# Partition sums of a modulation matrix-vector product: VectorE block transposes and four folding products per round in place of twelve one-column products

## Chip, cores and metric

One core of one Trainium2 chip. The metric is the device time of the kernel in microseconds (us), the median of several runs.

## What is computed

One layer of an encoder trunk in fp32, on 1024 prompt tokens and 512 sample tokens that share the weights, model width 1024:

```
mod = silu(c) @ ada_w + ada_b                      # 1024 x 9216, for c_prompt and c_sample
sh1, sc1, g1, sh2, sc2, g2, sh3, sc3, g3 = split(mod, 9)
x += 0.5 * g1 * swiglu1(modulate(rmsnorm(x), sh1, sc1))
x += g2 * mixing(modulate(rmsnorm(x), sh2, sc2))   # windowed attention and latent attention
x += 0.5 * g3 * swiglu2(modulate(rmsnorm(x), sh3, sc3))
x  = rmsnorm(x)
swiglu(h) = (silu(h @ wg) * (h @ wu)) @ wd         # inner width 2816
```

The change concerns the first line: how `silu(c) @ ada_w` is summed for the six last ninths of `mod` (48 column blocks of 128, each for two vectors c).

## The kernel before

`x` is held transposed, features on partitions (8 blocks of 128) and tokens in the free dimension (3 chunks of 512). Every fp32 product is split into high and low parts and done in three passes (`three_pass`, L457 to L460).

The first SwiGLU (f = 0) and the second (f = 1) run in 11 rounds each (`ffn_rounds`). A round handles two tiles of 128 of the inner width. On TensorE (`ffn_pe`, L474) it is twelve gate-up steps, numbered n * 3 + c with n = 0 to 3 (gate and up of the first tile, gate and up of the second) and chunk c = 0 to 2, of 8 * 3 = 24 matmuls each, and then the down stage, 24 outputs of 2 * 3 = 6 matmuls. ScalarE makes the high parts of the weights (`ffn_split_hi`, L425) and the SiLU, GpSimd the low parts (`ffn_split_lo`, L452), VectorE the product of gate and up and its low part (L594, L596) and the accumulation into x (L608). SyncE issues all loads in the order of `ffn_loads`.

Rounds 1 to 8 of the first SwiGLU carry, beside this, the 48 column blocks of `ada_w`, six a round (units r = 0 to 5). A unit has these parts:

- SyncE loads 1024 x 128 weights in four pieces of 128 KB into a ring of three (`ada_load`, L387 to L393). Each piece waits until VectorE has used the one three before it.
- VectorE (`ada_sum`, L427 to L444) multiplies the eight blocks of 128 rows by silu(c), one scalar per partition, and accumulates them into `ada_acc`, for both vectors c: 2 TENSOR_SCALAR (L441) and 14 SCALAR_TENSOR_TENSOR (L443) of 128x128. A wait on `ada_chain` stands between one k and the next.
- TensorE (`ada_reduce`, L464 to L472) sums `ada_acc` over the partitions with two matmuls against a column of ones, one for each vector c. These stand behind gate-up steps 1, 3, 4, 7, 8 and 9 (`ADA_AT`, L62), and each waits for VectorE's unit.
- VectorE (`ada_mods`, L572 to L580) adds the bias, once per round, after the first up product of the second tile; TensorE's down stage waits for that (L502), as its outputs use the same PSUM bank.

On VectorE's queue units 0 to 2 stand ahead of the three products L594/L596 of the first tile, units 3 to 5 between these and the three products of the second tile:

```
for t in range(2):
    for r in range(3 * t, 3 * t + 3) if ada else ():
        ada_sum(dve, it, r)
    for c in range(NCH):
        ...
```

The second SwiGLU's rounds are the same without the units.

Of the kernel before, what the change touches and what calls it, by code (L numbers as in the profile page):

```python
# [13 lines left out]
F32 = mybir.dt.float32  # L14
F32R = mybir.dt.float32r
BF16 = mybir.dt.bfloat16
ALU = mybir.AluOpType
ACT = mybir.ActivationFunctionType
AX_X = mybir.AxisListType.X

P = 128
D = 1024
KD = D // P
# [34 lines left out]
AR = 3  # L58
ADA_FIRST = 3 * KD
ADA_ITS = 8  # L60
ADA_PER = (NJ - ADA_FIRST) // ADA_ITS
ADA_AT = (1, 3, 4, 7, 8, 9)  # L62


def build(nc, io):

    with ExitStack() as ctx:
# [25 lines left out]
        def placed(offset, items):  # L93

            with ExitStack() as e:
                if offset:
                    e.enter_context(nc.sbuf_tensor(f"pad_{items[0][0]}", [P, offset // 4], F32))
                return [e.enter_context(nc.sbuf_tensor(name, shape, dt)) for name, shape, dt in items]
# [95 lines left out]

        x_sqm, = placed(HW + 37888, [("x_sqm", [P, 2, 2, TOK], F32)])
        x_sqw = placed(HW, [("x_sqw0", [P, 2, CH], F32)]) + placed(HW + 12288, [("x_sqw1", [P, 2, CH], F32)])
        x_sqa, = placed(HW + 34816, [("x_sqa", [P, CH], F32)])

        scr_sw = nc.dram_tensor("scr_sw", (NT, P, 2, 5 * P), F32, kind="Internal").ap()
# [184 lines left out]
        def ada_unit(it, r):  # L384
            return it * ADA_PER + (r - ADA_PER)

        def ada_load(sp, it, r):  # L387

            for q in range(KD // 2):
                i = r * (KD // 2) + q  # L390
                sp.wait_ge(ada_chain, ada_unit(it, r) * KD + (2 * q - 2 * AR + 2 + 2 * AR))
                src = ada_src[:, 2 * q:2 * q + 2, bass.ds((ada_unit(it, r) + ADA_FIRST) * P, P)]
                sp.dma_start(ada_r[:, i % AR, :, :], src).then_inc(ada_r_landed[i % AR], 16)  # L393

# [31 lines left out]

        def ada_sum(dve, it, r):  # L427

            a = r % 2
            dve.wait_ge(ada_red, ada_unit(it, r) + 1)  # L430
            for k in range(KD):
                i = r * (KD // 2) + k // 2
                if k % 2 == 0:
                    dve.wait_ge(ada_r_landed[i % AR], it * (ADA_PER * (KD // 2) // AR * 16) +
                                 (i // AR + 1 - ADA_PER * (KD // 2) // AR) * 16)
                if k > 0:
                    dve.wait_ge(ada_chain, ada_unit(it, r) * KD + (k + 2 * AR))
                for s in range(2):
                    acc_, w, c = ada_acc[:, a, s, :], ada_r[:, i % AR, k % 2, :], silu_c[:, k, s:s + 1]
                    if k == 0:  # L440
                        mm = dve.tensor_scalar(acc_, w, c, None, ALU.mult)  # L441
                    else:
                        mm = dve.scalar_tensor_tensor(out=acc_, in0=w, scalar=c, in1=acc_, op0=ALU.mult, op1=ALU.add)  # L443
                mm.then_inc(ada_chain, 1)  # L444

        def ffn_split_lo(pool, f):
            base = f * PER_FFN
# [13 lines left out]

        def ada_reduce(pe, it, r):  # L464

            if r == 0:
                pe.wait_ge(acc_done, it * (NCH * KD) + DS)
            pe.wait_ge(ada_chain, ada_unit(it, r) * KD + (KD + 2 * AR))
            for s in range(2):
                mm = pe.matmul(PS[:, 6, 2 * r + s:2 * r + s + 1], ada_acc[:, r % 2, s, :], ones[:, 0:1],  # L470
                               start=True, stop=True)
            mm.then_inc(ada_red, 1)  # L472

        def ffn_pe(pe, f):  # L474

            def body(it, ada):
                for n, c in gu_order(f, it):
                    t, role = n // 2, n % 2
                    pe.wait_ge(w_ready, it * UNITS + (f * PER_FFN + n + 1 + RS))
                    if n == 0:  # L480
                        pe.wait_ge(h_ready, (f * NCH + c + 2) * KD)

                    pe.wait_ge((silu_done, hid_ready)[role], it * 6 + (f * FT * NCH + t * NCH + c + 1))
                    if first_round(f, it) and (n, c) == (1, 1):
                        pe.wait_ge(ada_kept, 6)
                    for k in range(KD):
                        col = slice(c * CH, (c + 1) * CH)
                        w = slice(k * P, (k + 1) * P)
                        mm = three_pass(pe, PS[:, 3 * role + c, :], W_hi[:, n % WS, w], W_lo[:, n % WS, w],
                                        H_hi[:, k, col], H_lo[:, k, col], k == 0, k == KD - 1)  # L490
                    mm.then_inc(ffn_steps, 1)
                    if first_round(f, it) and (n, c) == (1, NCH - 1):
                        ada_turn(pe, 4)
                        ada_turn(pe, 5)
                    if ada and n * NCH + c in ADA_AT:
                        ada_reduce(pe, it, ADA_AT.index(n * NCH + c))
                    if f == 1 and isinstance(it, int) and it == 0 and (n, c) == (0, 0):
                        sums_pe(pe, 2, NCH - 1, 1)
                for t in range(2):
                    pe.wait_ge(w_ready, it * UNITS + (f * PER_FFN + 5 + t + RS))  # L500
                if ada:
                    pe.wait_ge(ada_mod_kept, it)  # L502
                for c in range(NCH):

                    pe.wait_ge(hid_ready, it * 6 + (f * FT * NCH + NCH + c + 1 + 3))
                    for m in range(KD):
                        i = c * KD + m

                        pe.wait_ge(acc_done, it * (NCH * KD) + (f * NPAIR * NCH * KD + i + 1))
                        for t in range(2):  # L510
                            w = slice(m * P, (m + 1) * P)
                            col = slice(c * CH, (c + 1) * CH)
                            mm = three_pass(pe, PS[:, 6 + i % DS, :], W_hi[:, 1 + t, w], W_lo[:, 1 + t, w],
                                            hid_hi[:, t, col], hid_lo[:, t, col], t == 0, t == 1)
                        mm.then_inc(ffn_steps, 1)
                        if f == 0 and last_round(it) and c > 0 and m in (3, 6):
                            sums_pe(pe, 1, c - 1, m // 6)
                        if f == 1 and last_round(it) and c > 0 and m % 2 == 1:
                            y_turn(pe, (c - 1) * TPC + m // 2)
                if f == 0 and last_round(it):  # L520
                    sums_pe(pe, 1, NCH - 1, 0)
                if f == 1 and last_round(it):
                    for j in range(TPC):
                        y_turn(pe, (NCH - 1) * TPC + j)

            ffn_rounds(pe, f, body)
# [44 lines left out]

        def ada_mods(dve, it):  # L572

            dve.wait_ge(ada_red, it * ADA_PER + 2)
            out = PS[:, 6, 0:2 * ADA_PER].rearrange("p (j s) -> p j s", s=2)
            for c in range(NCH):
                mm = dve.tensor_tensor(mod[:, bass.ds(it * ADA_PER + (ADA_FIRST - ADA_PER), ADA_PER), c],
                                       out[:, :, int(c * CH >= S_PROMPT)],
                                       par[:, bass.ds(it * ADA_PER + (ADA_FIRST - ADA_PER), ADA_PER)], ALU.add)
            mm.then_inc(ada_mod_kept, 1)  # L580
# [233 lines left out]
        def start_pe(pe):  # L814
            pe.sem_inc(x_turned, 2)
            pe.sem_inc(sq_used, 2)
            pe.sem_inc(ffn_steps, STEPS)
            pe.sem_inc(ada_red, 2)
            pe.wait_ge(rows_landed, 16 * len(row_plan))
            pe.wait_ge(consts_landed, 16)  # L820
            pe.transpose(PS[:, 4, 0:NROW], rows[0:NROW, :], ident[0:NROW, 0:NROW]).then_inc(par_psum, 1)
            x_turn(pe, 0)
            x_turn(pe, 1)
            sums_pe(pe, 0, 0)
            x_turn(pe, 2)
            pe.wait_ge(silu_ready, 1)
            ada_block(pe, 0)
            sums_pe(pe, 0, 1)
            ada_block(pe, 1)
            ada_turn(pe, 0)  # L830
            sums_pe(pe, 0, 2)
            for b in range(2, 6):
                ada_block(pe, b)
                if b < 4:
                    ada_turn(pe, b - 1)
                if b == 3:
                    ada_turn(pe, b)
# [51 lines left out]

        def start_dve(dve):  # L890
            dve.sem_inc(x_kept_v, 2)
            dve.sem_inc(ada_chain, 2 * AR)
            dve.sem_inc(prod_done, 3)
            dve.sem_inc(h_ready, KD)
            dve.sem_inc(hid_ready, 3)
# [30 lines left out]
        def first_gates(dve):  # L926
# [8 lines left out]
            mm = dve.tensor_scalar(hgate[:, 0, :, :], mod[:, G1 * KD:(G1 + 1) * KD, :], 0.5, None, ALU.mult)  # L935
            mm.then_inc(gate_ready, 1)
            dve.wait_ge(gate_ready, 1)

        def mix_weight_loads(sp):

# [1191 lines left out]
```

## Time and profile before

| | |
|---|---|
| median of 3 runs | 3251.19 us (3247.79 to 3257.03) |
| the profiled execution | 3253.1 us, span 3251.3 us |
| busy | TensorE 96%, VectorE 45%, ScalarE 29%, GpSimd 25% of the span |
| mean granted TensorE clock | 0.985 |

The span reaches from the first to the last instruction; the execution's own time is 1.8 us more. Busy times are in us, durations of one instruction in ns or us as named. A matmul's record is longer than the distance to the next one's start, since successive matmuls overlap; the distance of starts is what one costs. An fp32 matmul that is not split by hand leaves two records, two passes. A group marked x14 in a timeline is 14 records merged, with the time from the first one's start to the last one's end.

### The profile page before, as it was taken

What the parts mean: (1) busy time and instruction counts of PE and PEld (TensorE: products, weight loads), DVE (VectorE), ACT (ScalarE), POOL (GpSimd) and SP (SyncE); (2) the same over time, 40 slices, a digit from 0 to 9 for tenths busy, and PEclk for the clock granted to TensorE, in tenths of its full rate; (3) what the DMA queues carried; (4) which work ended last, traced back from release to release, by engine and by line L of the source; (5) the groups of instructions that cost most, each with busy time, mean ns of one, the idle gap of its engine ahead of it and who ended that gap; (6) DMA issues with size and microseconds to landing.
All of it is one profiled execution on the core that took longest, in us unless ns stands there. A gap on an engine that the chain in (4) does not pass through costs nothing.

```text
span 3251.3 us, 40519 instructions
## 1 busy us (share of the span) xinstructions
PE 3126.5 (96%) x14241; PEld 2481.7 (76%) x14241; DVE 1472.6 (45%) x2524; ACT 943.0 (29%) x1649; POOL 815.6 (25%) x543
## 2 busy tenths in 40 slices
PE   7999999999999998997889999999999999999998
PEld 2688888888888877885556666878888888888887
DVE  2566666666662245886453332352222232322234
ACT  3311111111111135775657775331111111111112
POOL 1111011111111143333546666521111111111110
PEclk9999999999999999998999999999999999999999
DMA  7112122121221123557412224311101111011102
GB/s 247 40 52 62 53 77 66 53 62 52 77 66 33 33 79 106 147 146 173 114 46 70 58 77 140 97 59 33 33 26 39 32 32 32 26 32 34 35 29 84
DMA packets 282856, 223.59 MB, mean 69 GB/s; under 512 B 17180, under 2 KB 254095, under 8 KB 282767
## 3 DMA queue, kind: packets, MB, share of 16 engines
q1 hardware_dynamic: 282766, 222.41, 23.3%
q8 instruction: 55, 0.90, 0.1%
q14 instruction: 35, 0.28, 0.0%
HBM read 176.91 MB, written 45.45 MB: 68 GB/s over the span
## 4 chain that ended last, share of the span: by engine, by line
PE 43%; POOL 8%; issue 6%; DVE 3%; ACT 1%; DMA 0%; DVEq 0%; POOLq 0%; ACTq 0%
PE PS L458 13%; PE PS L459 13%; PE PS L460 13%; POOL XT_r L1760 7%; PE PS L1467 0%; PE PS L695 0%; PE PS L1504 0%; DVE XT L608 0%; PE PS L1505 0%; DVE PS L594 0%; ACT z_sb L1038 0%; PE PS L1531 0%; PE PS L1532 0%; DVE kT_st L1216 0%; PE PS L1533 0%
## 5 line engine op out<-in xcount | busy, mean ns | idle before, releaser
L458 PE MATMUL PS<-H_hi,W_hi 128*128 128x512 f32 x2304 | 906.1, 393 | 7.7 <-POOL W_lo L1895 4.1
L460 PE MATMUL PS<-H_hi,W_lo 128*128 128x512 f32 x2304 | 898.6, 390 | 0.0
L459 PE MATMUL PS<-H_lo,W_hi 128*128 128x512 f32 x2304 | 898.0, 390 | 0.0
L452 POOL TENSOR_TENSOR W_lo<-raw,W_hi 128x1024 fp32r<-128x1024 f32 x132 | 317.0, 2408 | 1828.7 <-ACT W_hi L425 1828.7
L608 DVE SCALAR_TENSOR_TENSOR XT<-PS,mod,XT 128x512 f32<-128x512 f32 x528 | 395.2, 750 | 304.9 <-PE PS L460 304.7
L458 PEld LDWEIGHTS PS<-H_hi,W_hi 128*128 128x128 f32 x2304 | 433.6, 188 | 99.3 <-issue 10.8
L460 PEld LDWEIGHTS PS<-H_hi,W_lo 128*128 128x128 f32 x2304 | 433.2, 188 | 91.9
L459 PEld LDWEIGHTS PS<-H_lo,W_hi 128*128 128x128 f32 x2304 | 433.6, 188 | 90.1 <-issue 1.4
L425 ACT ACTIVATE W_hi<-raw 128x1024 fp32r<-128x1024 f32 x132 | 137.3, 1056 | 1224.9 <-PE PS L460 1224.4
L594 DVE TENSOR_TENSOR PS<-hid_g,PS 128x512 f32<-128x512 f32 x132 | 91.8, 695 | 823.7 <-PE PS L460 812.7
L458 PE MATMUL PS<-hid_hi,W_hi 128*128 128x512 f32 x1056 | 416.4, 394 | 6.8 <-DVE XT L608 5.3
L459 PE MATMUL PS<-hid_lo,W_hi 128*128 128x512 f32 x1056 | 411.5, 390 | 0.0
L460 PE MATMUL PS<-hid_hi,W_lo 128*128 128x512 f32 x1056 | 411.3, 389 | 0.0
L1760 POOL TENSOR_TENSOR XT_r<-XT,XT_r 128x512 fp32r<-128x512 f32 x224 | 286.6, 1287 | 208.5 <-ACT XT_r L1614 207.0
L443 DVE SCALAR_TENSOR_TENSOR ada_acc<-ada_r,silu_c,ada_acc 128x128 f32<-128x128 f32 x672 | 276.8, 453 | 14.2 <-DMA ada_r<-in_ada_w 2.0
L538 ACT ACTIVATE hid_hi<-PS 128x512 fp32r<-128x512 f32 x132 | 79.1, 599 | 583.2 <-DVE PS L594 583.2
L458 PEld LDWEIGHTS PS<-hid_hi,W_hi 128*128 128x128 f32 x1056 | 198.3, 188 | 58.9 <-DVE XT L608 17.8
L460 PEld LDWEIGHTS PS<-hid_hi,W_lo 128*128 128x128 f32 x1056 | 198.4, 188 | 41.8
L459 PEld LDWEIGHTS PS<-hid_lo,W_hi 128*128 128x128 f32 x1056 | 198.4, 188 | 40.9 <-issue 1.0
L1668 DVE TENSOR_REDUCE mbuf<-PS 128x1 f32<-128x1024 f32 (+1 forms) x96 | 100.5, 1047 | 164.7 <-PE PS L1478 164.7
L1608 ACT ACTIVATE XT<-PS 128x512 f32<-128x512 f32 x224 | 133.2, 595 | 107.0 <-PE PS L1514 66.3
L1614 ACT ACTIVATE XT_r<-XT 128x512 fp32r<-128x512 f32 x224 | 141.0, 629 | 5.3
(221 smaller groups left out, 3299.2 us busy)
## 6 DMA issues: line engine op xcount, KB each, us to landing
ada_r<-in_ada_w SPq DMA_DIRECT2D x192, 128.0 KB, 2.3
raw<-in_ffn_wg SPq DMA_DIRECT2D x44, 512.0 KB, 3.9
raw<-in_ffn_wu SPq DMA_DIRECT2D x44, 512.0 KB, 3.9
raw<-in_ffn_wd SPq DMA_DIRECT2D x44, 512.0 KB, 3.6
ada_w_sb<-in_ada_w SPq DMA_DIRECT2D x6, 2048.0 KB, 15.2
raw<-in_w_out SPq DMA_DIRECT2D x24, 512.0 KB, 3.6
scr_qb<-qT_st SPq DMA_DIRECT2D x24, 384.0 KB, 5.1
scr_kb<-kT_st SPq DMA_DIRECT2D x24, 384.0 KB, 6.5
```

What stands on the lines that cost most here:

```text
L425: act.activation(W_hi[:, n % WS, :], raw[:, n % RS, :], ACT.Copy).then_inc(w_hi_ready, 1)
L443: mm = dve.scalar_tensor_tensor(out=acc_, in0=w, scalar=c, in1=acc_, op0=ALU.mult, op1=ALU.add)
L452: pool.tensor_tensor(W_lo[:, n % WS, :], raw[:, n % RS, :], W_hi[:, n % WS, :].bitcast(F32), ALU.subtract).then_inc(w_ready, 1)
L458: pe.matmul(out, w_hi, m_hi, start=first, stop=False)
L459: pe.matmul(out, w_hi, m_lo, start=False, stop=False)
L460: return pe.matmul(out, w_lo, m_hi, start=False, stop=last)
L594: dve.tensor_tensor(PS[:, 3 + c, :], hid_g[:, t, col], PS[:, 3 + c, :], ALU.mult).then_inc(prod_done, 1)
L608: dve.scalar_tensor_tensor(out=xt, in0=PS[:, 6 + i % DS, :], scalar=hgate[:, g, m, c:c + 1], in1=xt, op0=ALU.mult, op1=ALU.add).then_inc(a ...
L1608: act.activation(e_slot(i), PS[:, 2 + i % 2, :], ACT.Exp).then_inc(exps_done, 1)
L1614: act.activation(p_hi(i), e_slot(i), ACT.Copy).then_inc(p_hi_done, 1)
L1668: dve.tensor_reduce(m[:, piece:piece + 1], PS[:, 0:un.nk // 4, :].rearrange("p b c -> p (b c)"), AX_X, ALU.max).then_inc(reds_done, 1)
L1760: pool.tensor_tensor(p_lo(i), e_slot(i), p_hi(i).bitcast(F32), ALU.subtract).then_inc(p_lo_done, 1)
```

## The change

VectorE now sums over groups of 32 partitions itself. At the end of a unit it transposes `ada_acc` (128x256) in blocks of 32x32 and sums each block's rows with a tensor_reduce (256 to 8 elements per partition) into `ada_part`. After step 9 of the round TensorE finishes all six units with four matmuls: stationary `fold` (128x32, four stacked identities, made once by VectorE in round 0), moving 128x12 of `ada_part`, one matmul for each group of 32 output partitions. The accumulator has one buffer in place of two, with the other half as the transpose's target; VectorE's wait for TensorE's reduction of two units ago is gone. A unit counts 10 on `ada_chain` in place of 8, and the loads' waits are renumbered so that each still waits for the use of the piece three before it.

```
-ADA_AT = (1, 3, 4, 7, 8, 9)
+ADA_AT = 9
+QB = 32
+ADA_N = KD + 2
...
+        fold, ada_part = placed(HW + 62464, [("fold", [P, QB], F32), ("ada_part", [P, ADA_PER, 2, P // QB], F32)])
...
-                sp.wait_ge(ada_chain, ada_unit(it, r) * KD + (2 * q - 2 * AR + 2 + 2 * AR))
+                back = (KD // 2 + q - AR) // (KD // 2) - 1
+                sp.wait_ge(ada_chain, (ada_unit(it, r) + back) * ADA_N + (2 * (q - AR - back * (KD // 2)) + 2 + 2 * ADA_N))
...
         def ada_sum(dve, it, r):
-            a = r % 2
-            dve.wait_ge(ada_red, ada_unit(it, r) + 1)
...
-                    acc_, w, c = ada_acc[:, a, s, :], ada_r[:, i % AR, k % 2, :], silu_c[:, k, s:s + 1]
+                    acc_, w, c = ada_acc[:, 0, s, :], ada_r[:, i % AR, k % 2, :], silu_c[:, k, s:s + 1]
...
+            dve.wait_ge(ada_chain, ada_unit(it, r) * ADA_N + (KD + 2 * ADA_N))
+            dve.transpose(ada_acc[:, 1, :, :].rearrange("p s c -> p (s c)"), ada_acc[:, 0, :, :].rearrange("p s c -> p (s c)")) \
+               .then_inc(ada_chain, 1)
+            dve.wait_ge(ada_chain, ada_unit(it, r) * ADA_N + (KD + 1 + 2 * ADA_N))
+            dve.tensor_reduce(ada_part[:, r, :, :].rearrange("p s j -> p (s j)"),
+                              ada_acc[:, 1, :, :].rearrange("p s (j k) -> p (s j) k", k=QB), AX_X, ALU.add) \
+               .then_inc(ada_chain, 1)
...
-        def ada_reduce(pe, it, r):
-
-            if r == 0:
-                pe.wait_ge(acc_done, it * (NCH * KD) + DS)
-            pe.wait_ge(ada_chain, ada_unit(it, r) * KD + (KD + 2 * AR))
-            for s in range(2):
-                mm = pe.matmul(PS[:, 6, 2 * r + s:2 * r + s + 1], ada_acc[:, r % 2, s, :], ones[:, 0:1],
-                               start=True, stop=True)
+        def ada_reduce(pe, it):
+
+            pe.wait_ge(acc_done, it * (NCH * KD) + DS)
+            pe.wait_ge(ada_chain, ada_unit(it, ADA_PER - 1) * ADA_N + 3 * ADA_N)
+            for j in range(P // QB):
+                mm = pe.matmul(PS[j * QB:(j + 1) * QB, 6, 0:2 * ADA_PER], fold[:, :],
+                               ada_part[:, :, :, j].rearrange("p r s -> p (r s)"), start=True, stop=True)
             mm.then_inc(ada_red, 1)
...
-                    if ada and n * NCH + c in ADA_AT:
-                        ada_reduce(pe, it, ADA_AT.index(n * NCH + c))
+                    if ada and n * NCH + c == ADA_AT:
+                        ada_reduce(pe, it)
...
-            dve.wait_ge(ada_red, it * ADA_PER + 2)
+            dve.wait_ge(ada_red, it)
...
+            dve.tensor_reduce(fold[:, :], ident[:, :].rearrange("p (j c) -> p c j", c=QB), AX_X, ALU.add).then_inc(ada_chain, 1)
```

## Rows read from the trace of the kernel before

**Rows 1.** The page, busy us (share of the span) and instructions of each engine.
```profile
PE 3126.5 (96%) x14241; PEld 2481.7 (76%) x14241; DVE 1472.6 (45%) x2524; ACT 943.0 (29%) x1649; POOL 815.6 (25%) x543
```

**Rows 2.** Windows, one such round: us, busy PE, PEld, DVE, ACT, POOL, clock, DMA.
```profile
405.00:506.40 101.40, 101.32 (x458) 83.74 (x457) 65.32 (x135) 12.55 (x18) 14.49 (x6) 1.00 0.21 62
```

**Rows 3.** Timeline of PE, rounds with and without units: start us, us, instruction.
```profile
314.50 0.50 PE L470 MATMUL PS<-ones,ada_acc 128*128 128x1 f32 x4
...
415.66 0.39 PE L460 MATMUL PS<-H_hi,W_lo 128*128 128x512 f32 x1
415.88 0.50 PE L470 MATMUL PS<-ones,ada_acc 128*128 128x1 f32 x4
416.25 0.49 PE L458 MATMUL PS<-H_hi,W_hi 128*128 128x512 f32 x1
...
2345.40 0.39 PE L458 MATMUL PS<-H_hi,W_hi 128*128 128x512 f32 x1
...
2443.71 0.39 PE L458 MATMUL PS<-H_hi,W_hi 128*128 128x512 f32 x1
```

**Rows 4.** Timeline of DVE, units 3 to 5 of that round [idle before <-releaser].
```profile
441.33 0.47 DVE L441 TENSOR_SCALAR ada_acc<-ada_r,silu_c 128x128 f32<-128x128 f32 x2
441.84 6.58 DVE L443 SCALAR_TENSOR_TENSOR ada_acc<-ada_r,silu_c,ada_acc 128x128 f32<-128x128 f32 x14
...
448.85 4.61 DVE L443 SCALAR_TENSOR_TENSOR ada_acc<-ada_r,silu_c,ada_acc 128x128 f32<-128x128 f32 x14
...
454.74 6.04 DVE L443 SCALAR_TENSOR_TENSOR ada_acc<-ada_r,silu_c,ada_acc 128x128 f32<-128x128 f32 x12 [0.22 <-DMA ada_r<-in_ada_w]
462.14 0.70 DVE L594 TENSOR_TENSOR PS<-hid_g,PS 128x512 f32<-128x512 f32 x1 [1.36 <-PE PS L460]
```

**Rows 5.** Timeline of PE, the last reduction of that round.
```profile
461.94 0.50 PE L470 MATMUL PS<-ones,ada_acc 128*128 128x1 f32 x4
```

**Rows 6.** Timeline of POOL, beside units 3 and 5.
```profile
441.72 2.39 POOL L452 TENSOR_TENSOR W_lo<-raw,W_hi 128x1024 fp32r<-128x1024 f32 x1 [16.03 <-ACT W_hi L425]
457.32 2.39 POOL L452 TENSOR_TENSOR W_lo<-raw,W_hi 128x1024 fp32r<-128x1024 f32 x1 [13.22 <-ACT W_hi L425]
```

**Rows 7.** Timeline of DVE, unit 1 and the third product of the first tile.
```profile
418.19 0.48 DVE L441 TENSOR_SCALAR ada_acc<-ada_r,silu_c 128x128 f32<-128x128 f32 x2 [3.01 <-DMA ada_r<-in_ada_w]
...
439.36 0.70 DVE L594 TENSOR_TENSOR PS<-hid_g,PS 128x512 f32<-128x512 f32 x1 [3.89 <-PE PS L460]
```

**Rows 8.** Timeline of SyncE's queue, the load behind the last unit's loads.
```profile
455.68 0.38 SPq L410 DMA_DIRECT2D raw<-in_ffn_wg  x1
```

**Rows 9.** VectorE instructions by line: duration ns min/median/max.
```profile
L1194 DVE TENSOR_REDUCE st<-kb_sb x12: 674/676/678, 1283.7 to 1503.9; 128x8 f32<-128x512 f32 x12
L1179 DVE TENSOR_TENSOR qb_sb<-qb_sb,tab_bq x12: 424/426/426, 1280.4 to 1501.4; 128x256 f32<-128x256 f32 x12
L1117 DVE TENSOR_SCALAR z_sb<-z_sb,st x12: 353/1542/2156, 1255.9 to 1478.9; 128x256 f32<-128x256 f32 x12
```

**Rows 10.** Timeline, TensorE's wait for VectorE early in the down stage.
```profile
475.49 1.50 DVE L608 SCALAR_TENSOR_TENSOR XT<-PS,mod,XT 128x512 f32<-128x512 f32 x2
...
475.82 0.39 PE L460 MATMUL PS<-hid_hi,W_lo 128*128 128x512 f32 x1
...
476.29 0.50 PE L458 MATMUL PS<-hid_hi,W_hi 128*128 128x512 f32 x1
...
476.62 0.40 PE L459 MATMUL PS<-hid_lo,W_hi 128*128 128x512 f32 x1
```

**Rows 11.** Timeline of PE in the attention stage, narrower weights.
```profile
1560.66 0.41 PE L1540 MATMUL PS<-ident,acc 66*128 66x66 f32 x4
1560.87 0.43 PE L1531 MATMUL PS<-XT_r,swa_v 128*66 128x512 f32 x1
1561.14 0.40 PE L1532 MATMUL PS<-XT_r 128*64 128x512 f32 x1
1561.38 0.40 PE L1533 MATMUL PS<-XT_r,swa_v 128*66 128x512 f32 x1
```

More of the change, by code:

```diff
@@ L436, in ada_sum @@
                 if k > 0:
-                    dve.wait_ge(ada_chain, ada_unit(it, r) * KD + (k + 2 * AR))
+                    dve.wait_ge(ada_chain, ada_unit(it, r) * ADA_N + (k + 2 * ADA_N))
                 for s in range(2):
-                    acc_, w, c = ada_acc[:, a, s, :], ada_r[:, i % AR, k % 2, :], silu_c[:, k, s:s + 1]
+                    acc_, w, c = ada_acc[:, 0, s, :], ada_r[:, i % AR, k % 2, :], silu_c[:, k, s:s + 1]
                     if k == 0:
@@ L817, in start_pe @@
             pe.sem_inc(ffn_steps, STEPS)
-            pe.sem_inc(ada_red, 2)
             pe.wait_ge(rows_landed, 16 * len(row_plan))
@@ L891, in start_dve @@
             dve.sem_inc(x_kept_v, 2)
-            dve.sem_inc(ada_chain, 2 * AR)
+            dve.sem_inc(ada_chain, 2 * ADA_N - 1)
             dve.sem_inc(prod_done, 3)
```

## The prediction

> **What bounds the kernel now.** The page comes first: TensorE is busy 96% of the span [rows 1], so the question is whether it ever stands still where the change works. The windows by round answer that: in a round with units TensorE is busy 101.32 of 101.40 us at the full clock [rows 2]. The timeline gives the pace. Two successive rounds with units have their first reduction at 314.50 and 415.88, a period of 101.38 us; two successive rounds of the second SwiGLU start at 2345.40 and 2443.71, a period of 98.31 us [rows 3]. The 3.07 us between them are what six reductions cost, 0.51 each. The direct rows agree: the L470 group follows its neighbour after 0.22 us, its four passes take 0.37 us until the next product starts [rows 3], and the rest is lost as a one-column pass is too short to hide the next weight load. Were one of the six waiting for VectorE, the period would show more; it doesn't. In a normal round a matmul costs (98.31 - 0.35) / 432 = 0.227 us (0.35 is a stall in the down stage that both kinds of round have, below), and a gate-up step of 24 of them 5.44 us.
>
> The second thing to see is how close VectorE is behind. Units 3 to 5 run without a pause worth naming from 441.33 to 460.78 (454.74 + 6.04), 19.45 us [rows 4], and the reduction that needs them starts at 461.94 [rows 5]: a slack of 1.16 us. Inside them lie two GpSimd subtractions, 441.72 and 457.32, 2.39 us each [rows 6], and VectorE stands for some 2 us in each: 14 operations of L443 take 6.58 us in unit 3, 4.61 in unit 4 [rows 4]. The next product, L594 at 462.14, is released by TensorE [rows 4]. So here VectorE has no spare time of the kind that its 45% busy share [rows 1] suggests.
>
> **What the change removes.** Six reductions a round, 3.07 us of TensorE time that nothing covers, in 8 rounds: 24.6 us. VectorE's wait for the reduction of two units ago goes as well. It is worth nothing: each such reduction stands at least two steps ahead, and no row shows VectorE idle for it.
>
> **What it adds on TensorE.** Four matmuls of two passes each, 8 passes with 32 columns of weights and 12 columns of data. Upper bound by the old reductions: 0.37 / 4 = 0.09 us a pass, plus 0.14 (0.51 - 0.37) behind the group, 0.88 us [rows 3]. Lower bound by the small transposes of the attention: four records from 1560.66 until 1560.87, 0.05 us each [rows 11], so 0.4 + 0.14 = 0.54 us. I take the middle, 0.70 us a round, since neither row has this shape.
>
> On the switch to 32-column groups: products with 66, 64 and 66 columns of weights start 0.27 and 0.24 us apart [rows 11], hardly more than the 0.227 of full ones, so I charge nothing. The Trainium skill (TensorEngine Tiling (Array Packing), Key Properties) says that a change of the tiling mode drains TensorE. Whether the 64-column product of these rows is tiled can't be seen, so the trace neither confirms nor refutes it. By the rule each of two switches a round would cost what one matmul overlaps the next, 0.39 - 0.23 = 0.16 us, so 0.33 a round and 2.6 us in all.
>
> **What it adds on VectorE.** Per unit a transpose of 128x256 and a tensor_reduce from 256 to 8, each behind a wait. The reduce of 128x512 takes 0.676 us [rows 9]; with the 0.16 us that such an instruction has beside its elements (two-input operations take 0.70 for 512, 0.426 for 256 [rows 4, 9], so 0.27 is for 256) half of the elements give 0.42. No transpose is in this trace. The nearest row is an operation of the same 128x256, 0.426 [rows 9]; I take 0.42. Bounds: 0.35, the fastest that a one-input operation of that size ran [rows 9]; above, 0.70, if four-byte elements went through at half the rate (0.16 + 2 x 0.27). Two waits for itself add 0.035 each, which is the gap between L441's end (441.33 + 0.47) and L443's start at 441.84 [rows 4]. Together x = 0.91 us a unit, 0.77 (without the gaps) to 1.19.
>
> The Trainium skill (VectorE: DVE Perf Modes, The three transpose paths) gives 311 ns for a 128x128 transpose in bf16. An estimate from it, with 128 more columns at the 1.05 ns that rows 9 show per column, is 0.45 us, which would put 0.7 us on the sum.
>
> **Where x lies.** For units 0 to 2 it is covered. VectorE idles 3.01 us for a load ahead of unit 1 and 3.89 us for TensorE ahead of the third product [rows 7]; the first hides unit 0's x, the second holds 2x = 1.8 and the 1.5 us by which TensorE comes earlier (three reductions fewer by then). The product itself is needed far later. For units 3 to 5 it isn't covered. Their start is tied to that third product, so to step 5; the fold stands behind step 9. Between the two TensorE saves the reductions of units 3 and 4, 1.02 us, so of the 1.16 us of slack 0.14 is left, and VectorE needs 3x = 2.73 more. So **TensorE, which never waited here, now waits for VectorE** in each round. GpSimd's second subtraction comes 0.51 us earlier with step 8 and blocks VectorE as before.
>
> What such a wait costs beyond the lateness is seen where it exists now. L608's first half ends at about 476.24, the product that it releases starts at 476.29 and the next 0.33 later [rows 10]: 0.05 for the signal and 0.10 for a weight load that nothing hides. The stall is then 2.73 - 0.14 + 0.15 = 2.74 us. Against this, VectorE waits for loads in these units, 0.22 us ahead of 454.74 alone [rows 4]; while it transposes, the ring of three fills up, and I give back 0.3, between nothing and twice the 0.22. Stall: 2.44 us a round.
>
> **The queue of SyncE.** It issues as many loads as before, and the thresholds still name the use three pieces before. The last piece of unit 5 moves with VectorE, about 2x later, and the next round's first weight load, at 455.68 [rows 8], stands behind it. It is needed when the gate-up steps end, two steps (10.9 us) behind 461.94. That is over 17 us away; it costs nothing. Likewise behind VectorE's late fold: product and mods of the second tile follow at once and are needed at step 12. The one-off making of `fold` in round 0 lies in idle VectorE time.
>
> **The sum.** Per round -3.07 + 0.70 + 2.44 = +0.07 us, in 8 rounds +0.6. Against the profiled execution that is 3253.1 + 0.6 = 3253.7; that execution lies 1.9 us above the median of the runs, so I forecast 3251.8. A difference of 0.3%, 9.8 us or 1.22 us a round, is about what a measurement of this kernel can tell from no change.
>
> Ends of this case: x 0.77, 0.44 given back and the fold at 0.54 give a stall of 1.88 and -0.65 a round, 3246.0; x 1.19, nothing given back and the fold at 0.88 give a stall of 3.58 and +1.39 a round, 3262.3.
>
> **Rivals.**
> - *TensorE doesn't wait, and the whole saving shows.* Then -3.07 + 0.70 = -2.37 a round, 3232.2 us. It needs VectorE's addition to cost under 0.05 us a unit, or its units to run faster, say if the transposes and reduces filled the time in which GpSimd blocks it. Against it: at GpSimd's second subtraction VectorE will be in the middle of unit 5's products, and the slack of 0.14 us is counted in the timeline. In between, faster than 0.3% needs a stall of 1.15 us or less, so x below 0.53 even with 0.44 given back, under what transpose and reduce cost together by any row. 0.10.
> - *The transpose is dear, and the same wait is longer: slower.* Place: the end of units 3 to 5. The trace has no transpose, and if a four-byte element took four slots of time, 0.16 + 4 x 0.27 = 1.24 us, x would be 1.73, the stall 5.20 with nothing given back, and the round 2.83 us longer: 3273.8 us. It decides from x = 1.19, a transpose of 0.71 us (stall 3.59 + 0.70 - 3.07 = 1.22). For it: no row bounds the operation itself, and the top of my range for x touches the point. Against it: the reduce and the two-input operations of the trace all cost about 1.05 ns an element [rows 9]. 0.18.
> - *TensorE pays for the fold what it saved*, by eight small weight loads that nothing hides, 0.3 us a pass, 2.54 in all. Then with the stall +1.91 us a round, 3267.1 us. L470's group at 0.09 a pass speaks against it. 0.05.
>
> **How the numbers follow.** Forecast case 0.67, of which 0.60 within 0.3%, 0.02 faster, 0.05 slower. With the rivals' 0.10, 0.18 and 0.05: faster 0.12, same 0.60, slower 0.28. The range takes the forecast's ends, 2.5 us more below for the scatter of the runs, and above goes on to the third rival's time, so that about 0.2 is left out: 3243.5 to 3267.
>
> **What the profile after would show.** L470's successor: 8 passes in each of 8 rounds, 64 records of 128x12. The period of these rounds near 101.4, with TensorE idle before the fold for some 2.3 us, released by the tensor_reduce; without that wait the period would be 99.0. VectorE: 48 transposes and 48 reduces near 0.42 us each; no 1.36 us of idle time ahead of L594 behind unit 5, as the product then starts straight behind the reduce. The idle time ahead of unit 1 shrinks by x. I am wrong if TensorE's wait is missing, if it is over 3.6 us, or if the fold takes over 1.2 us.

## The result, and the profile after

The changed kernel takes 3258.47 us (median of 8 runs, 3254.01 to 3263.66), the one before 3250.64 (8 runs, 3247.52 to 3257.03). The ratio is 1.0023, 95% interval 1.0014 to 1.0032: 7.8 us or 0.24% slower, a small loss, under the 0.3% that I had called no change. The forecast was 3251.8.

The page's engine row, to set beside [rows 1]: TensorE is busy 9 us less in a span that is 6.7 us longer.

```profile
span 3258.0 us, 40343 instructions
...
PE 3117.2 (96%) x14113; PEld 2470.4 (76%) x14113; DVE 1508.9 (46%) x2621; ACT 942.7 (29%) x1649; POOL 814.8 (25%) x543
```

The timeline of PE around the fold (L478) of one round, and the fold of the next, answers to [rows 3, 5]:

```profile
460.72 0.39 PE L469 MATMUL PS<-H_hi,W_lo 128*128 128x512 f32 x1
463.24 0.26 PE L478 MATMUL PS<-ada_part,fold 128*32 128x12 f32 x8 [2.13 <-DVE ada_part L451]
463.43 0.52 PE L467 MATMUL PS<-H_hi,W_hi 128*128 128x512 f32 x1
463.77 0.61 PE L468 MATMUL PS<-H_lo,W_hi 128*128 128x512 f32 x1
464.17 0.63 PE L469 MATMUL PS<-H_hi,W_lo 128*128 128x512 f32 x1
464.60 0.63 PE L467 MATMUL PS<-H_hi,W_hi 128*128 128x512 f32 x1
...
565.83 0.26 PE L478 MATMUL PS<-ada_part,fold 128*32 128x12 f32 x8 [2.13 <-DVE ada_part L451]
```

Before the change the neighbour of the last reduction of this round [rows 5] was

```profile
461.71 0.39 PE L460 MATMUL PS<-H_hi,W_lo 128*128 128x512 f32 x1
```

Three things are to be seen. The fold starts 2.52 us after its neighbour, where the reduction of before started 0.23 after its own: TensorE waits for VectorE's tensor_reduce, 2.29 us between the two starts, in a place where it did not wait before. The eight passes of the fold then take only 0.19 us. And the matmuls behind it start 0.43 us apart, with records of 0.63 us, where 0.227 and 0.39 are normal. The windows ahead of the fold, just behind it and later say why (us, busy PE, PEld, DVE, ACT, POOL, granted clock, DMA share, GB/s):

```profile
405.00:463.00 58.00, 56.11 (x248) 46.14 (x246) 49.16 (x116) 9.31 (x13) 12.12 (x5) 1.00 0.32 92
463.30:467.30 4.00, 4.00 (x18) 3.15 (x19) 1.40 (x5) 1.08 (x2) 0.00 (x0) 0.57 0.00 1
467.50:507.50 40.00, 39.91 (x176) 32.67 (x175) 19.20 (x26) 2.14 (x3) 2.39 (x1) 1.00 0.08 23
```

The granted clock is 0.57 in the 4 us behind the fold: after standing still TensorE ran at the lower of its two levels, 1.2 in place of 2.4 GHz, for eight or nine matmuls, and then at the full one again. All eight rounds with units show it. Before the change the clock was 1.00 throughout such a round [rows 2].

VectorE in the timeline, units 3 to 5 of that round, against [rows 4]:

```profile
441.36 0.48 DVE L443 TENSOR_SCALAR ada_acc<-ada_r,silu_c 128x128 f32<-128x128 f32 x2
441.87 6.58 DVE L445 SCALAR_TENSOR_TENSOR ada_acc<-ada_r,silu_c,ada_acc 128x128 f32<-128x128 f32 x14
448.48 0.45 DVE L448 STREAM_TRANSPOSE ada_acc<-ada_acc 128x256 f32<-128x256 f32 x1
448.96 0.42 DVE L451 TENSOR_REDUCE ada_part<-ada_acc 128x8 f32<-128x256 f32 x1
449.30 0.47 DVE L443 TENSOR_SCALAR ada_acc<-ada_r,silu_c 128x128 f32<-128x128 f32 x2
...
455.68 6.58 DVE L445 SCALAR_TENSOR_TENSOR ada_acc<-ada_r,silu_c,ada_acc 128x128 f32<-128x128 f32 x14
462.29 0.45 DVE L448 STREAM_TRANSPOSE ada_acc<-ada_acc 128x256 f32<-128x256 f32 x1
462.77 0.42 DVE L451 TENSOR_REDUCE ada_part<-ada_acc 128x8 f32<-128x256 f32 x1
463.10 0.69 DVE L602 TENSOR_TENSOR PS<-hid_g,PS 128x512 f32<-128x512 f32 x1
```

The three units run from 441.36 to 463.19 (the end of the last reduce), 21.83 us against 19.45 before. The product L602 starts behind the last reduce without the 1.36 us of idle time that [rows 4] show.

The period, from one fold to the next (565.83 - 463.24 = 102.59 here, 102.53 us on average over seven), is 4.22 us above the 98.31 of a round without units; before the change it was 3.07 above [rows 3]. So eight rounds lost 9.2 us. The rest of the profiled execution came out 2.5 us shorter than before, in stages that the change doesn't touch. Such a difference says nothing: behind round 8 the code is the same in all kernels of this document, yet in their eleven traces that part takes 2231 to 2242 us, at a mean granted clock of 0.984 to 0.980, the longest at the lowest. A difference of a few us between two medians can come from there, so what happens in the rounds is read from the periods.

### The profile page after: what moved, and what is told of

Read it like the earlier page. It is cut to its first block, busy times and chain, and to the rows that moved or that the text cites. A ratio compares the mean times of both kernels' runs of the same rounds, so it can differ in the third digit from the quotient of the medians.

```text
span 3258.0 us, 40343 instructions
## 1 busy us (share of the span) xinstructions
PE 3117.2 (96%) x14113; PEld 2470.4 (76%) x14113; DVE 1508.9 (46%) x2621; ACT 942.7 (29%) x1649; POOL 814.8 (25%) x543
## 4 chain that ended last, share of the span: by engine, by line
PE 45%; POOL 6%; issue 5%; DVE 4%; ACT 1%; DVEq 0%; POOLq 0%; ACTq 0%
PE PS L467 13%; PE PS L468 13%; PE PS L469 13%; POOL XT_r L1768 6%; PE PS L1475 1%; PE PS L1512 0%; PE PS L1539 0%; PE PS L1540 0%; PE PS L1541 0%; PE PS L1513 0%; PE PS L1499 0%; PE PS L1479 0%; PE PS L703 0%; DVE XT L616 0%; PE PS L1515 0%
## 5 line engine op out<-in xcount | busy, mean ns | idle before, releaser
L602 DVE TENSOR_TENSOR PS<-hid_g,PS 128x512 f32<-128x512 f32 x132 | 91.6, 694 | 799.1 <-PE PS L469 788.1
L445 DVE SCALAR_TENSOR_TENSOR ada_acc<-ada_r,silu_c,ada_acc 128x128 f32<-128x128 f32 x672 | 290.3, 473 | 11.9
```

The costliest lines, as they stand in the source:

```text
L602: dve.tensor_tensor(PS[:, 3 + c, :], hid_g[:, t, col], PS[:, 3 + c, :], ALU.mult).then_inc(prod_done, 1)
```

## Experiments

Theory A: of the 4.22 us, VectorE's lateness makes the wait, the wait brings the half clock, and the fold itself is cheap. Theory B: the half clock comes with the 32-column matmuls. The first four kernels tell them apart.

**The fold one step later** (`e1_fold10`).

```
-ADA_AT = 9
+ADA_AT = 10
```

> The fold stands one gate-up step later, behind step 10 in place of 9. In the changed kernel VectorE is ready 2.3 us after step 9 ends, and a step is 5.44 us, so TensorE should find everything done. Theory A (the round lost 2.3 us to the wait, 0.3 to the fold, and 1.7 to half clock that follows the wait): no wait, no half clock, period 98.3 + 0.3 = 98.6 us in place of 102.55, time 3258 - 32 = 3227 us, faster than before by 22 to 24 us. Theory B (the half clock comes from the fold's 32-column matmuls, not from the wait): period 98.6 + 1.7 = 100.3, time about 3240 us, with matmuls 0.43 us apart behind the fold. Theory C (VectorE's later unit or its mods now hold up something else): a new wait in the down stage, period over 99.

3227.6 us, ratio to the kernel before 0.9932 (0.9918 to 0.9945). In the timeline of PE the fold follows its neighbour after 0.31 us, and the matmuls behind it keep their pace:

```profile
458.71 0.39 PE L469 MATMUL PS<-H_hi,W_lo 128*128 128x512 f32 x1
459.02 0.26 PE L478 MATMUL PS<-ada_part,fold 128*32 128x12 f32 x8
459.21 0.50 PE L467 MATMUL PS<-H_hi,W_hi 128*128 128x512 f32 x1
459.55 0.40 PE L468 MATMUL PS<-H_lo,W_hi 128*128 128x512 f32 x1
459.78 0.39 PE L469 MATMUL PS<-H_hi,W_lo 128*128 128x512 f32 x1
```

The period is 98.72 us on average (98.70 to 98.75), 0.41 above a round without units. This is what a fold costs that waits for nothing. The lines agree: with the fold between them the first and the last matmul start 1.07 us apart, 0.39 more than three distances of 0.227. Theory B falls: the same 32-column matmuls bring no half clock in any round. This version beats both kernels, by 25 us the one before.

**The wait filled with matmuls** (`e2_fill`).

```
             pe.wait_ge(acc_done, it * (NCH * KD) + DS)
+            for k in range(9):
+                pe.matmul(PS[:, 7, :], W_hi[:, 0, (k % KD) * P:(k % KD + 1) * P], H_hi[:, k % KD, 0:CH], start=True, stop=True)
             pe.wait_ge(ada_chain, ada_unit(it, ADA_PER - 1) * ADA_N + 3 * ADA_N)
```

> Nine full matmuls (128 columns of weights, 512 of data) into the unused PSUM bank 7 are put ahead of TensorE's wait for the fold; their sums are used by nobody. They fill 9 x 0.227 = 2.04 of the 2.3 us wait and change nothing of when VectorE is ready. Theory A (half clock follows TensorE's standing still): the wait shrinks to about 0.25 us, no half clock, period 102.55 - 1.7 = 100.85 us, time about 3245 us. Theory B (it follows the fold itself): period stays near 102.5 and the time near 3258 us.

3250.55 us, ratio 0.9991 (0.9981 to 1.0000), 5.5 us over the time that I expected; the period came out as expected. VectorE is as late as in the changed kernel; the fold still stands 2.5 us behind the last useful matmul, but the clock stays up:

```profile
458.90 0.39 PE L469 MATMUL PS<-H_hi,W_lo 128*128 128x512 f32 x1
459.13 2.20 PE L477 MATMUL PS<-H_hi,W_hi 128*128 128x512 f32 x9
461.42 0.25 PE L480 MATMUL PS<-ada_part,fold 128*32 128x12 f32 x8
461.60 0.50 PE L467 MATMUL PS<-H_hi,W_hi 128*128 128x512 f32 x1
461.94 0.40 PE L468 MATMUL PS<-H_lo,W_hi 128*128 128x512 f32 x1
```

Period 100.90 us in every round. So wait and fold together cost 100.90 - 98.31 = 2.59 us, of which the wait is 100.90 - 98.72 = 2.18 by the period of `e1_fold10`, and the half clock costs 102.53 - 100.90 = 1.63. That is the changed kernel's loss taken apart. More useless work made it faster: by 13 us in the eight rounds by these periods, by 8 us between the medians, and by 9.6 if each median is set against the kernel before that ran beside it.

**A shorter wait** (`e3_skip34`, `e4_skip3`). Both leave out transpose and reduce of some units (the modulation blocks of these are not computed, so the output is not the layer's; `ada_part` is set to zero once at the start). The counts on `ada_chain` that go missing with them are made up for.

```
-                mm.then_inc(ada_chain, 1)
+                mm.then_inc(ada_chain, 3 if k == KD - 1 and r in (3, 4) else 1)    # e4_skip3: r in (3,)
+            if r in (3, 4):
+                dve.wait_ge(ada_chain, ada_unit(it, r) * ADA_N + (KD + 2 + 2 * ADA_N))
+                return
```

> Leaves out the transpose and the tensor_reduce of units 3 and 4 of each round (their 12 modulation blocks per vector are wrong). VectorE is ready 2 x 0.91 = 1.82 us earlier, so the wait ahead of the fold falls from 2.3 to about 0.5 us. Theory A with a wait this short not lowering the clock (as the 0.35 us stall of every down stage does not): period 98.3 + 0.5 + 0.3 = 99.1, time about 3231 us. Theory A with any wait lowering it: 100.8, 3244 us. Theory B (fold lowers it): also 100.8, 3244 us.

> Leaves out the transpose and the tensor_reduce of unit 3 alone. VectorE is ready 0.91 us earlier, the wait ahead of the fold falls from 2.3 to about 1.4 us. Without half clock the period is 98.3 + 1.4 + 0.3 = 100.0 and the time about 3238 us; with half clock in each of the 8 rounds 101.7 and 3251 us. Theory A leaves open which; if only some rounds show it, the time lies between.

Without units 3 and 4: 3236.54 us, period 99.49, wait 0.8 us. Without unit 3: 3241.78 us, period 100.29, wait 1.6 us (1.87 between two starts). No round of either has half clock. The waits are 0.3 and 0.2 longer than expected: VectorE's three units end 0.66 us earlier without the transpose and reduce of unit 3, and 1.47 earlier without those of units 3 and 4, not 0.91 and 1.82. The wait that I put in their place ends the overlap of two units, 0.12 us each time, and the 14 operations of unit 5 take 6.66 and 6.69 us, not 6.58; where the last 0.1 us comes from is not shown. TensorE's wait itself in the timeline:

```profile
457.60 0.26 PE L481 MATMUL PS<-ada_part,fold 128*32 128x12 f32 x8 [1.48 <-DVE ada_part L454]
457.78 0.50 PE L470 MATMUL PS<-H_hi,W_hi 128*128 128x512 f32 x1
458.12 0.39 PE L471 MATMUL PS<-H_lo,W_hi 128*128 128x512 f32 x1
458.35 0.40 PE L472 MATMUL PS<-H_hi,W_lo 128*128 128x512 f32 x1
```

**A longer wait** (`e5_twice`).

```
+            if r >= 3:
+                dve.transpose(ada_acc[:, 1, :, :]..., ada_acc[:, 0, :, :]...).then_inc(ada_twice, 1)
+                dve.wait_ge(ada_twice, it * 3 + (r - 5))
             dve.transpose(ada_acc[:, 1, :, :]..., ada_acc[:, 0, :, :]...)
```

> The changed kernel with the transpose of units 3, 4 and 5 made twice (same result). Each costs 0.45 us and a gap of 0.03, so VectorE is 1.44 us later and the wait ahead of the fold grows from 2.13 to 3.6 us. Theory A with a half-clock stretch that is the same whatever the wait (3.4 us of it, 1.7 us lost): period 102.53 + 1.44 = 103.97 us, time 3258.5 + 11.5 = 3270 us. If the stretch grows with the wait, to twice its length: 105.7 us and 3284 us. Theory that the wait is partly covered by something else: less than 103.5.

Median 3281.81 us, ratio 1.0089 (1.0069 to 1.0109), four runs from 3272.03 to 3282.86. TensorE is idle for 3.65 us ahead of the fold, as expected (3.79 in the first round). The profiled execution is the fastest of the four, and in it the rounds differ: periods of 102.46 to 105.09 us. One round of eight has no half clock, and three have twice as much of it as a round of the changed kernel (6.8 us at the lower level in place of 3.4). The third round and the fourth:

```profile
468.74 0.30 PE L483 MATMUL PS<-ada_part,fold 128*32 128x12 f32 x8 [3.65 <-DVE ada_part L456]
468.97 0.80 PE L472 MATMUL PS<-H_hi,W_hi 128*128 128x512 f32 x1
469.57 0.63 PE L473 MATMUL PS<-H_lo,W_hi 128*128 128x512 f32 x1
...
572.59 0.26 PE L483 MATMUL PS<-ada_part,fold 128*32 128x12 f32 x8 [3.65 <-DVE ada_part L456]
572.77 0.50 PE L472 MATMUL PS<-H_hi,W_hi 128*128 128x512 f32 x1
573.11 0.40 PE L473 MATMUL PS<-H_lo,W_hi 128*128 128x512 f32 x1
```

The mean period of 104.04 lies at my first number, but as an average of unequal rounds: the clock's part is not a fixed price for each wait. The three slower runs took 9 to 11 us more than the profiled one at a mean granted clock of 0.978, against its 0.982. That is some 27 us more at the half clock, an estimate from these two shares, which costs about 13. Whether it fell in these rounds or in later stages is not shown, as no trace of them was taken.

**The fold behind the last step** (`e6_fold11`): `ADA_AT = 11`.

> The fold behind step 11, the last of the gate-up steps. TensorE again needs no wait for VectorE's units, but VectorE's mods stand on its queue ahead of the second and third product of the second tile and wait for the fold. Theory: these two products and their low parts (about 2.05 us each) then all lie behind step 11, VectorE is through 4.7 us after it in place of 2, and TensorE's third down output waits for the first accumulation, about 5.5 us after step 11 where it could start 2.7 us after: 2.5 to 3 us of wait in the down stage, perhaps 0.5 more for the mods themselves. Period 98.72 + 2.7 = 101.4 us (103.1 with half clock behind the wait), time 3227.6 + 22 = 3249 us (3263 with half clock). Rival: nobody waits for these products in time, and the period is 98.7 and the time 3228 us as with the fold behind step 10.

3249.49 us, ratio 0.999 (0.998 to 1.0), period 101.10 us. VectorE's queue gives the reason, seen in the list of waits of one round (line, what it waited for: us, times, longest):

```profile
DVE mod L585 <- PE PS L478: 7.2, 1, 7.2
...
PE PS L467 <- DVE XT L616: 1.6, 1, 1.6
...
PE PS L467 <- issue: 0.8, 1, 0.8
```

The mods, VectorE's additions of the bias, wait 7.2 us for the fold, and two products queue behind them. TensorE pays 0.8 us at the start of the down stage and 1.6 later for the first accumulation. The profile names nobody for the 0.8 ("issue"); in the kernel's order it is the wait for the mods, which stands there. The two make up the 2.38 us between 101.10 and 98.72. One step more gives back 21 of the 25 us that the fold behind step 10 wins, each against the kernel before beside it. Neither wait brought half clock.

**VectorE's addition without the fold** (`e7_dve_only`), the kernel before with

```
                 mm.then_inc(ada_chain, 1)
+            dve.wait_ge(ada_chain, ada_unit(it, r) * KD + (KD + 2 * AR))
+            dve.transpose(ada_t, ada_acc[:, a, :, :]...).then_inc(ada_x, 1)
+            dve.wait_ge(ada_x, ada_unit(it, r) * 2 + 3)
+            dve.tensor_reduce(ada_part[:, r, :], ada_t..., AX_X, ALU.add).then_inc(ada_x, 1)
+            dve.wait_ge(ada_x, ada_unit(it, r) * 2 + 4)
```

> The kernel before with VectorE's addition alone: each unit also transposes its accumulator (into unused memory) and reduces it, the results are used by nobody, and TensorE keeps its six reductions with their places and waits. Unit 5's sums then end 2 x 0.91 = 1.8 us later, and 0.2 more as the units no longer overlap at their ends, less 0.3 of waits for loads; of this 1.16 us was slack. So a wait of 0.5 to 0.7 us ahead of the sixth reduction, nowhere else, and too short for half clock: period 101.38 + 0.6 = 102.0 us, time 3252 + 5 = 3257 us. Rival (VectorE had more room than I counted): period 101.4, time 3252 us.

3258.22 us, ratio 1.0016 (1.0006 to 1.0025), period 102.29 us. Only the sixth reduction waits, 0.84 us between starts in each round where I expected 0.5 to 0.7, and the clock stays up:

```profile
361.97 0.39 PE L469 MATMUL PS<-H_hi,W_lo 128*128 128x512 f32 x1
363.05 0.60 PE L479 MATMUL PS<-ones,ada_acc 128*128 128x1 f32 x4 [0.69 <-DVE ada_acc L446]
363.51 0.48 PE L467 MATMUL PS<-H_hi,W_hi 128*128 128x512 f32 x1
363.83 0.39 PE L468 MATMUL PS<-H_lo,W_hi 128*128 128x512 f32 x1
```

**A wait nearly as long as the changed kernel's, without the fold** (`e8_wait_only`): the same kernel with two more transposes in unit 3 and one in unit 4.

```
+            for n in range((0, 0, 0, 2, 1, 0)[r]):
+                dve.transpose(ada_t, ada_acc[:, a, :, :]...).then_inc(ada_x, 1)
+                ...
```

> The kernel before with VectorE's addition alone, and three more transposes (two in unit 3, one in unit 4), so that TensorE's wait ahead of the sixth reduction grows by 3 x 0.48 = 1.44 us: from 1.07 us between two starts, as with one transpose and reduce a unit, to 2.51, the distance that the changed kernel has. There is no 32-column matmul in it. Theory A (the wait alone brings half clock): matmuls 0.43 us apart behind the sixth reduction, 1.7 us lost a round, period 102.27 + 1.44 + 1.7 = 105.4 us and about 3283 us. Theory B (it takes wait and fold together): 103.7 us and 3270 us.

3277.98 us, ratio 1.0076 (1.0058 to 1.0095). The sixth reduction now starts 2.37 to 2.40 us after its neighbour, 0.1 short of the 2.51 that I aimed at. Half clock follows in five of the eight rounds: over the 5.5 us from the reduction's start the granted clock is 0.69 in these and 1.00 in the three others. The periods behind it are 105.15 to 105.23 us with half clock and 103.62 or 103.63 without. Two rounds of the same trace with the same wait:

```profile
783.14 0.61 PE L484 MATMUL PS<-ones,ada_acc 128*128 128x1 f32 x4 [2.00 <-DVE ada_acc L446]
783.61 0.48 PE L472 MATMUL PS<-H_hi,W_hi 128*128 128x512 f32 x1
783.92 0.40 PE L473 MATMUL PS<-H_lo,W_hi 128*128 128x512 f32 x1
784.16 0.40 PE L474 MATMUL PS<-H_hi,W_lo 128*128 128x512 f32 x1
...
886.76 0.61 PE L484 MATMUL PS<-ones,ada_acc 128*128 128x1 f32 x4 [2.01 <-DVE ada_acc L446]
887.23 0.48 PE L472 MATMUL PS<-H_hi,W_hi 128*128 128x512 f32 x1
887.54 0.44 PE L473 MATMUL PS<-H_lo,W_hi 128*128 128x512 f32 x1
887.78 0.63 PE L474 MATMUL PS<-H_hi,W_lo 128*128 128x512 f32 x1
888.21 0.63 PE L472 MATMUL PS<-H_hi,W_hi 128*128 128x512 f32 x1
```

The measured time lies between my two numbers. No 32-column matmul is in this kernel, so a wait alone is enough for half clock and theory A stands, but near this length it happens in some rounds and not in others.

**How much room step 10 has** (`e9_fold10_twice`): `ADA_AT = 10` with the doubled transposes of `e5_twice`.

> The fold behind step 10 and the transpose of units 3, 4 and 5 made twice. Behind step 9 TensorE would wait 3.65 us for VectorE; step 10 is 5.44 us, so 1.8 us of room is left and nothing should change against the fold behind step 10 with one transpose: period 98.7 us, no half clock, time 3228 us. Rival (VectorE's work delays the products of the second tile, and these the down stage): period above 99 us, time over 3230 us.

3231.55 us (3227.93 to 3234.45), ratio 0.9934 (0.9917 to 0.9951), period 98.71 us in the mean. The time is 3.5 us over the expected one and over the 3230 of the rival, but the rival's sign, a period above 99, is not there: period and ratio are those with one transpose (98.72 and 0.9932). Where TensorE waits, VectorE's 1.4 us a round cost 12 us by the periods and 20 by the medians (`e5_twice` and the changed kernel, each against the kernel before beside it); here they cost nothing that can be measured.

All of it in one table. The kernel before ran beside each group of kernels, with medians of 3250.6 to 3253.6 us; the ratios above are to those. "Distance" is that between the starts of the fold (or sixth reduction) and its neighbour:

| kernel | distance, us | rounds of 8 with half clock | period, us | median, us |
|---|---|---|---|---|
| before | 0.23 | 0 | 101.36 (101.38 between the two of [rows 3]) | 3250.64 |
| changed | 2.52 | 8 | 102.53 | 3258.47 |
| e1, fold at 10 | 0.32 | 0 | 98.72 | 3227.6 |
| e2, filled | 2.52, all but 0.25 of it filled | 0 | 100.90 | 3250.55 |
| e3, units 3 and 4 left out | 1.04 | 0 | 99.49 | 3236.54 |
| e4, unit 3 left out | 1.87 | 0 | 100.29 | 3241.78 |
| e5, doubled | 4.04 (first round 4.18) | 7 | 104.04 | 3281.81 |
| e6, fold at 11 | 0.32 (waits of 0.8 and 1.6 later) | 0 | 101.10 | 3249.49 |
| e9, fold at 10, doubled | 0.32 | 0 | 98.71 | 3231.55 |
| e7, VectorE's part alone | 1.07 | 0 | 102.29 | 3258.22 |
| e8, and three transposes more | 2.39 | 5 | 104.5 | 3277.98 |

## Why the prediction was right or wrong

**The removal, 3.07 us a round: right.** With the fold at step 10 the period falls to 98.72; with the 0.39 taken off that the lines of `e1_fold10` show for the fold, 98.33 is left, and the floor was 98.31.

**VectorE's addition: right.** The transpose takes 0.445 us (I took 0.42), the reduce 0.420 (0.42), the gaps 0.03. The three units run 21.83 us; I had 19.45 + 2.73 - 0.3 = 21.88. The Trainium skill's 311 ns for 128x128 in bf16 (VectorE: DVE Perf Modes, The three transpose paths), carried to this size, gave an estimate of 0.45, and the trace agrees with 0.445.

**The cover: right.** The first tile's units hide theirs: VectorE's idle time ahead of the third product fell from 3.89 us [rows 7] to 1.50.

```profile
439.39 0.69 DVE L602 TENSOR_TENSOR PS<-hid_g,PS 128x512 f32<-128x512 f32 x1 [1.50 <-PE PS L469]
```

Ahead of unit 1 it fell from 3.01 to 2.45, by 0.56 and not by the whole x of 0.91 that I had. The second tile's units hide nothing, and TensorE waits where it never waited. The wait costs 2.18 us a round (`e2_fill` against `e1_fold10`); I had 2.44. `e7_dve_only` shows VectorE's lateness alone: 0.84 us of wait after slack and waits for loads, and a period 0.93 longer than the 101.36 that the kernel before has in the mean.

**The fold: priced too dear.** I took 0.70 us between 0.54 and 0.88; it costs 0.41 where nothing waits, less than my lower end. Its eight passes take 0.19 us, 0.024 each, half of the 0.05 that I took as the least from 66-column transposes [rows 11]: with 32 columns of weights and 12 of data a pass is shorter still. In `e1_fold10` the first fold matmul starts 0.09 us later than a usual one, and the product behind the fold takes 0.11 more until the next starts. What the Trainium skill says of a drain at a mode switch (TensorEngine Tiling (Array Packing), Key Properties) may be part of these or not; no run here separates it. Both together are 0.20 us, so the 0.33 a round that I had worked out by the rule does not fit in.

**The step that failed is the price of the wait.** I read it from the 0.35 us stall of the down stage [rows 10], "0.05 for the signal and 0.10 for a weight load that nothing hides", and took this price to hold for a wait six times as long. It doesn't: behind 2.3 us the clock is halved, 1.63 us a round, 13.0 us in eight rounds, and no term of my sum had it. `e2_fill` measures it with VectorE's lateness unchanged, `e8_wait_only` brings it without the fold. Fold and wait came out 0.55 us a round cheaper than I had, 4.4 us in all. So the eight rounds lose 9.2 us where I had 0.6, and without the half clock they would have won 3.8. That the measured time lies within my range and within 0.3% of no change is luck in part: two terms that were too dear made up for a third of the one that was missing. The mechanism that I named, TensorE waiting for VectorE, was right, the sum was not.

**The rivals.** The full saving didn't come, as argued. The dear transpose was wrong, 0.445 against the 0.71 from which it would have decided. The dear fold was wrong, 0.024 us a pass against its 0.3; its time, 3267.1, is also 0.6 us too high by its own sum of +1.91 a round, which gives 3266.5 from the base that the other cases use. A wait that slows what comes after it wasn't among them.

## What to carry to other kernels

Before an engine is given the bound engine's work, measure its slack at the point where the bound engine next needs it, not its busy share: here VectorE was 45% busy and had 1.16 us. When results are gathered to be used once, put the use as late as its own consumers allow: step 9 loses 8 us, as VectorE is not through yet, step 10 wins 25, and step 11 next to nothing, as the consumer (the mods) then holds up two products on its queue. A wait of a few us on TensorE has two prices, its length and what the clock does after it, and a stall that stands in the trace already tells the second only for its own length.

## What was unexpected of the hardware

TensorE's granted clock fell to half after single waits amid otherwise dense matmuls. No round did so with a distance of 1.87 us or less, five of eight did with 2.4, all eight with 2.52, seven of eight with 4.04 or more (the one without stood in the same trace with the same wait). So the length of the wait isn't all that decides; what else does, these runs leave open. And the small matmuls were cheaper than any row of before suggested, eight passes of 32 by 12 columns in 0.19 us.
